# Start of a hybrid encoder step: order of the bias chain, rounding of w_up and w_down, k/v staging buffers

### What is the reference?

```python
h = x
xn = rms(h) * g_mix
b, c, u, q, k, v = split(xn @ w_in)              # 512,512,512,512,128,128
y_conv = b * causal_dwconv3(c * u)
# 64-token chunks; a query sees its chunk, two chunks before, 16 meta rows
s = q @ k.T / 8 + t5_bias(table)                 # 8 q heads, 2 kv heads
p = exp(s - m) / (sum(exp(s - m)) + exp(sink - m))
y_attn = p @ v
h += concat(rms(y_conv)*g1, rms(y_attn)*g2) @ w_out
h += relu(rms(h)*g_mlp @ w_up)**2 @ w_down        # 1024 -> 4096 -> 1024
y = rms(h) * g_fin
# outputs: y of prompt and sample, k/v of the last window, of the meta rows
# and of the sample, conv states
```

### What was edited?

- The loads of table, gmix and the one-hot rows, then x of the meta tile and of tile 0, are issued before all else; the other small loads, the bias chain and the staging of weights follow. From the fifth piece on the weight loads wait for gsk. The last steps of the bias chain wait in the scheduler for all weights.
- gmlp, the zeroing of kzs and kzms and the sample's conv state are issued once the bias chain is done; the sample's caches come after the mixing groups of tiles 0 and 1 and the first four ring loads. The sample's keys are transposed straight into kzs and kzms.
- w_up: float32 loads into idle hidT (4 slots of 1 MB), a copy to bfloat16 on Pool into two idle xh buffers, a store to the scratch.
- w_down: in the first pass the ring load reads the float32 weights with a cast; each buffer is stored to the scratch from the ring.
- k/v outputs go through three staging buffers, the third in gfin, instead of one. There are five V buffers, not six.

```diff
-NRING = 6
+NRING = 5
-        kvst = sb("kvst", [128, 128], F32)
+        kvb = [sb("kvst%d" % i, [128, 128], F32)[:] for i in range(2)] + [gfin[:, 896:1024]]
@@ prep_bias
-            yield from on("sp", lambda e: e.dma_start(out=ohs, in_=oh_d), writes=[r_Sb[0], r_Sb[1]], dma=True)
...
+            while wdone[0] < 16:
+                yield S.now + 0.3
             yield from on("dve", lambda e: e.memset(bias[64:128, :, 0:64], BIG), writes=[r_bias])
@@ stage_weights
+                while n >= 4 and r_gsk.lw is None:
+                    yield S.now + 0.1
                 for k in range(2):
...
+                                  reads=[r_gsk] if n >= 4 else [], writes=[rs[k]], dma=True, chan=("stg", n % 6, k))
@@ v_evac
-                P.add("dve", lambda e: e.tensor_copy(out=kvst[0:n, :], in_=bt[0:n, off:off + 128]), writes=[br, r_kvst])
-                store(dout_ap, kvst[0:n, :], [r_kvst], chan)
+                kv, r_kv = kvb[kvi], r_kvb[kvi]
+                P.add("dve", lambda e: e.tensor_copy(out=kv[0:n, :], in_=bt[0:n, off:off + 128]), writes=[br, r_kv])
+                store(dout_ap, kv[0:n, :], [r_kv], (chan, kvi))
@@ casts -> convert
-            for m in range(2):
-                for i in range(16):
-                    src = (wup_d, wdn_d)[m][i].rearrange("p k c -> p (k c)")
-                    n = 16 * m + i
-                    pr = [r_wsc[(n - 1) // 16][(n - 1) % 16]] if n else r_WOUT
-                    yield from on("pool", lambda e: e.dma_start(out=wsc[m][i], in_=src), reads=pr, writes=[r_wsc[m][i]],
-                                  dma=True)
+            flat = hidT[:].rearrange("p f t -> p (f t)").bitcast(F32)
+            for i in range(16 + 3):
+                if i < 16:
+                    sl = i % 4
+                    src = wup_d[i].rearrange("p k c -> p (k c)")
+                    yield from on("pool", lambda e: e.dma_start(out=flat[:, 2048 * sl:2048 * sl + 2048], in_=src),
+                                  writes=r_hidT[8 * sl:8 * sl + 8], dma=True, chan=("cv", sl))
+                if i >= 3:
+                    n = i - 3
+                    sl, cb, r_cb = n % 4, xh[1][1 + n % 2][:].bitcast(BF16), r_xh[1][1 + n % 2]
+                    yield from on("pool", lambda e: e.tensor_copy(out=cb, in_=flat[:, 2048 * sl:2048 * sl + 2048]),
+                                  reads=r_hidT[8 * sl:8 * sl + 8], writes=[r_cb])
+                    P.add("pool", lambda e: e.dma_start(out=wsc[0][n], in_=cb), reads=[r_cb], writes=[r_wsc[0][n]], dma=True)
                     ring_state["cast"] = n + 1
@@ issue_wload
-            while ring_state["cast"] <= n and n < 32:
+            while n < 16 and ring_state["cast"] <= n:
                 S.step(S.first())
...
+            if 16 <= n < 32:
+                src, rr = wdn_d[i].rearrange("p k c -> p (k c)"), []
+            else:
+                src, rr = wsc[m][i], [r_wsc[m][i]]
+            P.add("pool", lambda e: e.dma_start(out=t[:], in_=src), reads=rr, writes=[r], dma=True, load=True)
@@ take_wload
+            if t is not None:
+                P.add("pool", lambda e: e.dma_start(out=wsc[m][i], in_=t[:]), reads=[r], writes=[r_wsc[m][i]], dma=True)
@@ c_ok
-                if tl.kind == "prompt" and tl.t == 1 and S.alive(sth):
-                    return False
@@ start of the program
-        S.spawn(load_mt())
-        S.spawn(feeder(sups[0], None))
-        wth = S.spawn(stage_weights())
-        prep_small()
-        bth = S.spawn(prep_bias())
-        S.join(wth)
-        prep_late()
-        sample_v()
-        sample_ctx()
-        sth = S.spawn(sample_prep())
-        S.spawn(casts())
+        P.add("sp", lambda e: e.dma_start(out=Sflat[0:32, 0:HLEN], in_=oh_d), writes=[r_Sb[0], r_Sb[1]], dma=True)
+        S.join(*[S.spawn(load_x(tl, s)) for tl, s in ((mt, 0), (tiles[0], 0), (tiles[0], 1))])
+        prep_small()
+        bth = S.spawn(prep_bias())
+        S.spawn(load_mt())
+        S.spawn(feeder(sups[0], None))
+        S.spawn(stage_weights())
+        S.spawn(late())
+        sth = []
+        S.spawn(convert())
         run_main([], mix_groups(mt, "qc"))
...
         for _ in range(4):
             issue_wload()
+        sample_v()
+        sth.append(S.spawn(sample_prep()))
```

More of the change, by code:

```diff
@@ L435, in build @@
         r_kzs = [Res("kzs%d" % a) for a in range(2)]
-        kzms = [sb("kzms%d" % a, [128, 2, 17], BF16) for a in range(2)]
+        kzms = [sb("kzms%d" % a, [128, 2, 32], BF16) for a in range(2)]
         r_kzms = [Res("kzms%d" % a) for a in range(2)]
@@ L494, in build @@
         table = sb("table", [32, 8], F32)
-        kvst = sb("kvst", [128, 128], F32)
-        r_kvst = Res("kvst")
+        kvb = [sb("kvst%d" % i, [128, 128], F32)[:] for i in range(2)] + [gfin[:, 896:1024]]
+        r_kvb = [Res("kvst%d" % i) for i in range(3)]
         r_small = {n: Res("g_" + n) for n in ("table", "gmix", "convw", "gout", "gmlp", "t15", "snk")}
@@ L506, in prep_small @@
         def prep_small():
-            for n, tl, src in (("gmix", gmix, gmix_d), ("table", table, table_d),
-                               ("t15", t15, table_d[15:16, :].partition_broadcast(128)),
+            for n, tl, src in (("t15", t15, table_d[15:16, :].partition_broadcast(128)),
                                ("snk", snk, sinks_d.partition_broadcast(128)), ("convw", convw, convw_d),
@@ L560, in stage_weights @@
                     yield S.now + 0.1
+                while n >= 4 and r_gsk.lw is None:
+                    yield S.now + 0.1
                 for k in range(2):
-                    yield from on("pool", lambda e: e.dma_start(out=stg[k][:, 0:w], in_=src[:, k, :]), writes=[rs[k]],
-                                  dma=True, chan=("stg", n % 6, k))
+                    yield from on("pool", lambda e: e.dma_start(out=stg[k][:, 0:w], in_=src[:, k, :]),
+                                  reads=[r_gsk] if n >= 4 else [], writes=[rs[k]], dma=True, chan=("stg", n % 6, k))
                 sths.append(S.spawn(scale(n, dst, rw, g, rg, [stg[k][:, 0:w] for k in range(2)], rs)))
@@ L685, in k_evac @@
                 if tl.last:
-                    P.add("dve", lambda e: e.tensor_copy(out=kvst[:], in_=bt[:, 128:256]), writes=[br, r_kvst])
-                    store(pk_d, kvst[:], [r_kvst], "pk")
+                    P.add("dve", lambda e: e.tensor_copy(out=kvb[0], in_=bt[:, 128:256]), writes=[br, r_kvb[0]])
+                    store(pk_d, kvb[0], [r_kvb[0]], "pk")
             elif tl.kind == "meta":
@@ L691, in k_evac @@
                                                          in_=bt[g * 64:(g + 1) * 64, 0:16]), writes=[br, r_kzm])
-                P.add("dve", lambda e: e.tensor_copy(out=kvst[:, 0:16], in_=bt[:, 0:16]), writes=[br, r_kvst])
-                store(pmk_d, kvst[:, 0:16], [r_kvst], "pmk")
+                P.add("dve", lambda e: e.tensor_copy(out=kvb[0][:, 0:16], in_=bt[:, 0:16]), writes=[br, r_kvb[0]])
+                store(pmk_d, kvb[0][:, 0:16], [r_kvb[0]], "pmk")
             else:
@@ L699, in k_evac @@
                               writes=[br, r_kzs[a]])
-                P.add("dve", lambda e: e.tensor_copy(out=kvst[:, 0:64], in_=bt[:, 0:64]), writes=[br, r_kvst])
-                store(sk_d, kvst[:, 0:64], [r_kvst], "sk")
+                P.add("dve", lambda e: e.tensor_copy(out=kvb[0][:, 0:64], in_=bt[:, 0:64]), writes=[br, r_kvb[0]])
+                store(sk_d, kvb[0][:, 0:64], [r_kvb[0]], "sk")
         def v_block(tl, bt, br, off, c0, n):
@@ L707, in v_block, with v_evac @@
                       reads=[r_WIN[0][k]] + tl.rx, writes=[br])
-        def v_evac(bt, br, off, n, dst, dst_r, dout_ap, chan):
+        def v_evac(bt, br, off, n, dst, dst_r, dout_ap, chan, kvi=1):
             src = bt[0:n, off:off + 128].rearrange("p (g c) -> p g c", g=2)
@@ L758, in g_q3v @@
                     for a in range(2):
-                        v_evac(bt, br, 256 + 128 * a, 32, vview(Vsn[a], 32), r_Vsn[a], sv_d[32 * a:32 * a + 32, :], "sv")
+                        v_evac(bt, br, 256 + 128 * a, 32, vview(Vsn[a], 32), r_Vsn[a], sv_d[32 * a:32 * a + 32, :], "sv", 1 + a)
             def seg(t, j0):
@@ L844, in stage_D @@
                 yield S.now + 0.3
-            while S.alive(bth) or (tl.kind == "sample" and S.alive(sth)):
+            while S.alive(bth) or (tl.kind == "sample" and S.alive(sth[0])):
                 yield S.now + 0.3
@@ L992, in spill @@
             yield from on("sp", lambda e: e.dma_start(out=gfin[:], in_=gfin_d.partition_broadcast(128)),
-                          writes=[r_xv] + r_Vsw + r_Vsn + r_VmTs[0] + r_VmTs[1], dma=True)
+                          writes=[r_xv, r_kvb[2]] + r_Vsw + r_Vsn + r_VmTs[0] + r_VmTs[1], dma=True)
         def finale():
@@ L1023, in build, with convert @@
         ring_state = {"pending": [], "left": 32 * NS, "n": 0, "cast": 0}
-        def casts():
+        def convert():
             while wdone[0] < 16:
                 yield S.now + 0.3
-            for m in range(2):
```

(61 more changed lines are left out.)

### Where does the old version spend its time?

How to read it: one execution, slowest core, us unless ns; L and a number is a source line. 1 busy time by engine, 2 the same in 40 slices (tenths; PEclk the granted TensorE clock), 3 DMA queues, 4 the chain that set the end, 5 groups by cost and what they waited for, 6 DMA issues and landing times.

```text
span 3029.9 us, 74057 instructions; the slowest of 8 cores (3003.1 to 3029.9 us)
## 1 busy us (share of the span) xinstructions
PE 2747.4 (91%) x20388; PEld 1879.3 (62%) x20388; DVE 1462.4 (48%) x3022; ACT 1403.2 (46%) x3543; POOL 337.2 (11%) x639
## 2 busy tenths in 40 slices
PE   0547889999999999999999999999999999999998
PEld 0423665757666675767567575757667576666757
DVE  1743554636364463726355363635546363644611
ACT  2335336264554627354453636445362645445260
POOL 4101101010101101010101101010010101011010
PEclk9878999999999999999999999999999999999999
DMA  9578955454636546464645646463655646464553
GB/s 247 107 127 144 149 153 142 120 184 109 202 100 181 135 118 192 103 197 107 195 105 138 182 110 181 110 203 100 168 145 114 189 107 199 99 186 132 122 159 109
DMA packets 391145, 444.62 MB, mean 147 GB/s; under 512 B 300152, under 2 KB 301552, under 8 KB 390736
## 3 DMA queue, kind: packets, MB, share of 16 engines
q0 software_dynamic: 82816, 299.05, 35.4%
q1 hardware_dynamic: 307920, 140.84, 21.0%
HBM read 352.71 MB, written 51.74 MB: 133 GB/s over the span
## 4 chain that ended last, share of the span: by engine, by line
PE 82%; DMA 6%; DVE 5%; ACT 2%; issue 2%; SPq 2%; DVEq 0%; ACTq 0%; POOLq 0%
PE p_bank L1077 28%; PE p_bank L1127 26%; PE p_bank L663 15%; PE p_bank L973 6%; PE p_bank L936 3%; PE p_bank L884 2%; DMA s_h1nT<-s_xsb 2%; DMA s_xsT<-s_xsb 2%; DMA s_ring<-wup_s 1%; DMA s_PT<-s_Pn 1%; PE p_bank L705 1%; DVE s_xsb L625 1%; DVE s_xh L977 1%; DVE s_xh L1134 1%; SPq L534 1%
## 5 line engine op out<-in xcount | busy, mean ns | idle before, releaser
L1127 PE MATMUL p_bank<-s_ring,s_hidT 128*128 128x256 bf16 x8192 | 964.5, 273 | 48.6 <-DVE s_xh L1134 40.2
L1077 PE MATMUL p_bank<-s_h1nT,s_ring 128*128 128x512 bf16 x4096 | 927.8, 382 | 56.2 <-DMA s_h1nT<-s_xsb 34.6
L1127 PEld LDWEIGHTS p_bank<-s_ring,s_hidT 128*128 128x128 bf16 x8192 | 794.4, 98 | 194.7 <-issue 61.0
L1077 PEld LDWEIGHTS p_bank<-s_h1nT,s_ring 128*128 128x128 bf16 x4096 | 397.1, 98 | 518.8 <-issue 84.4
L663 PE MATMUL p_bank<-s_xsT,s_WIN 128*128 128x256 bf16 (+1 forms) x4488 | 533.5, 272 | 22.6 <-DMA s_xsT<-s_xsb 22.6
L663 PEld LDWEIGHTS p_bank<-s_xsT,s_WIN 128*128 128x128 bf16 x4488 | 434.0, 99 | 118.8 <-issue 26.0
L1061 ACT ACTIVATE p_bank<-p_bank 128x512 f32<-128x512 f32 x528 | 304.0, 576 | 97.6 <-PE p_bank L1077 73.1
L1062 ACT ACTIVATE s_hidT<-p_bank 128x512 bf16<-128x512 f32 x512 | 305.8, 597 | 47.9 <-ACT p_bank L1061 1.1
L898 ACT ACTIVATE s_Sb<-s_Sb,s_st 128x273 f32<-128x273 f32 (+1 forms) x528 | 269.0, 512 | 99.1 <-DVE s_st L890 55.6
L1048 POOL DMA_DIRECT2D s_ring<-wdn_s x256 | 136.5, 533 | 1360.2 <-PE p_bank L1127 736.4
L616 ACT ACTIVATE s_xsb<-s_xh 128x1024 bf16<-128x1024 f32 (+2 forms) x130 | 136.7, 1052 | 271.6 <-DVE s_xh L977 192.7
(11 more groups left out here) (120 smaller groups left out, 1763.5 us busy)
## 6 DMA issues: line engine op xcount, KB each, us to landing
s_ring<-wup_s POOLq DMA_DIRECT2D x256, 512.0 KB, 4.7
s_ring<-wdn_s POOLq DMA_DIRECT2D x256, 512.0 KB, 4.1
s_xh<-xp SPq DMA_DIRECT2D x64, 512.0 KB, 7.1
yp<-s_xh SPq DMA_DIRECT2D x64, 512.0 KB, 4.6
wup_s<-wup POOLq DMA_DIRECT2D x16, 512.0 KB, 5.8
wdn_s<-wdn POOLq DMA_DIRECT2D x16, 512.0 KB, 7.2
s_hidT<-win POOLq DMA_DIRECT2D x16, 384.0 KB, 10.8
s_hidT<-wout POOLq DMA_DIRECT2D x8, 512.0 KB, 20.5
```

The lines of the kernel that those rows point to most:

```text
L1077: P.add("pe", lambda e: e.matmul(bt[:], lhsT=wt[:, k, (f % 2) * 128:(f % 2) * 128 + 128], rhs=h1nT[:, k, :], start=(k == 0), stop=(k == 7) ...
L1127: P.add("pe", lambda e: e.matmul(o, lhsT=hidT[:, f, 128 * b:128 * b + 128], rhs=wt[:, k, :], start=(f == 0 and b % 2 == 0), stop=(f == 31 ...
```

### How fast was the old version?

| | |
|---|---|
| median, lowest, highest of 3 runs | 3042.39, 3033.63, 3274.39 us |
| profiled execution, its time and its span | 3031.48, 3029.9 us |
| PE busy | 2747.4 us, 91% |
| first L1077 matmuls of pass 1 in the chain | 211.55 us |
| those of pass 2 | 442.36 us |
| first L1127 matmuls of pass 1 in the chain | 323.46 us |
| PE busy, 0 to 25, 25 to 50, 50 to 75 us | 0, 5.28, 0.08 us |
| DMA, the same stretches | 243, 232, 268 GB/s |
| DMA share, 250 to 300, 300 to 360 us | 1.02, 1.04 |
| PE busy, 540 to 720 us | 176.11 of 180 us |
| median landing of a ring load of w_up, of w_down (all passes) | 4.7, 4.1 us |

### What did the forecast say?

From the second MLP pass on TensorE was taken to bound the kernel, so only the first 442 us could win: 27 (start) + 22 (up half) - 6 (down half) = 43 us off 3,038, giving 2,995 us, between 2,950 and 3,035.

### Did it help?

The edit cost 2.4% of the run time.

The changed kernel takes 3113.07 us (median), the kernel before 3040.06 us in the same comparison: ratio 1.0235, 95% interval 1.0216 to 1.0253. It is slower, against a forecast of 2,995 us between 2,950 and 3,035 us. Medians are of all runs and ratios of the fast ones alone, because in some executions the cores of one die show a lower granted clock and take longer; of such a profile (experiment 1) only the other die is read. The profiled execution took 3113.55 us, its slowest core spans 3112.0 us.

The account below looks back on a forecast made before the run.

Parts of the forecast that it names:

- the bias chain and the staging buffers: Start: bias chain first, gmlp later and separate buffers; TensorE's main stream starts near 52 us, about 27 us saved.
- the four attention blocks behind it keep their length: After the start: no change in length, since w_up's loads and stores fill the DMA engines as the old casts did.
- 6 us lost in the down half: First MLP pass, down half: w_down's casts come back as float32 ring loads with their stores, 6 us lost.
- The up half's gain: First MLP pass, up half: the w_down casts, some 115 us, leave it; 22 us saved.
- pass 2, which the forecast called untouched: MLP passes from the second on: bound by TensorE and left as they are, 172 us a pass.
- The rival that was named: Down half: Pool's in-order queue holds ring loads back, DMA-bound 181 us instead of 119, ending at 3,073 us; slower 0.06.

Follow-up runs that it names:

- experiment 1: The changed kernel with each first-pass store of a w_down ring buffer issued two tiles earlier; ratio to the kernel before 1.0113 (1.0048 to 1.0178).

### Why was the prediction wrong?

The kernel became slower, by 2.35%, because both new ways of making bfloat16 weights put DMA work in front of something that was waiting: w_up's loads delay the attention transposes of the start, and w_down's stores delay the ring loads of the first two passes. Each costs about 1.6%. With w_up put back to the old casts the ratio to the kernel before falls from 1.0235 to 1.0077, with w_down put back to 1.0078, with both put back to 0.996 (0.9937 to 0.9982).

**Right: the bias chain and the staging buffers.** The forecast took the stand of SyncE's queue at the bias loads and VectorE's 29.0 us wait for one staging buffer off the path, and let the main stream of TensorE start at 52 us instead of 79 us. It starts at 55.52 us, and that wait is gone. With both weights by the old casts, this is the part that is left: the MLP begins at 194.8 us instead of 212.6 us (times of stretches here are medians of the eight cores), a gain of 18 us against 27 forecast; part of it goes again in the first down half, which there takes 114.3 us instead of 106.1.

**Wrong, the first failed step: "the four attention blocks behind it keep their length".** It took the new way of w_up as equal in load to the old casts because both would fill the DMA engines; it did not ask how much stands in flight. The old casts did not fill them (busy 0.69 to 0.77 in each 25 us from 100 to 200 us), and they went one at a time; the new way keeps up to four loads of 1 MB and their stores in flight. The first two attention transposes then land in 20.1 and 24.8 us instead of 3.1 to 4.9 us for the first three before, and the second of them stands in the chain with its 24.83 us. The MLP begins at 240.6 us in place of the 186 us that 27 us less would have meant; with w_up put back to casts it begins at 195.4 us, so this step alone costs 45 us. That it is the depth, the landings in the traces show, over all eight cores from 75 to 215 us, sorted by the transfers of 384 KB or more that had been issued and not landed when the transpose was issued. In the kernel before 57 of 64 attention transposes stand beside at most 512 KB and land in 4.9 us (median). In the changed kernel 22 of 56 do, and land in 3.8 us; 29 stand beside 2.5 MB or more, and land in 20.7 us. And with only one load in flight they land in 4.3 us (median) and the MLP begins at 203.4 us. But then the conversion lasts until 265 us instead of 212, hidT is not free, and the up half takes 139.6 us instead of 86.7: 3118.36 us in all. The old chain of casts, 16 times about 6 us, has neither fault. The chain before already had the sign: one attention transpose of 17.13 us at 135.90 us, where four ring loads of 512 KB were being issued, and the first pass's two x transposes of about 24 us beside casts and ring loads.

The Trainium skill, "DMA: Bandwidth & Descriptors", section "Queues, rings and completion order", says that each DMA engine takes turns between the queue rows that have work, a packet at a time. That would let a transpose in between bulk loads but make it pay a turn for each of its packets. It does not explain the depth: Pool's transfers are one queue in the profile (q0), SyncE's another (q1), and by turns between two queues one would expect a transpose to pay much the same beside one load as beside four, where 4.3 us and 20 to 25 us were measured. No run here shows the turns themselves, and why depth delays a transpose stays open.

**Wrong in size, the second failed step: "6 us lost in the down half".** The up half's gain was about right: 101.4 to 86.7 us, 15 us in the median and 25 us on the profiled cores, 22 forecast. (The forecast read the halves before from the profiled core, 111.8 and 119.1 us, the longest of the eight.) The down half grew from 106.1 to 146.4 us, 40 us, and pass 2, which the forecast called untouched, from 171.4 to 192.6 us. The forecast counted bytes and treated the store of each buffer as one more transfer. In fact Pool's list has load, store, load, store; each load fills the buffer whose store was issued just before, so it waits for that landing (7.5 us in the median), and the next store stands behind it in the list. On the profiled core all 16 such loads, the first four of pass 2 among them, begin 2.5 to 3.1 us after that landing, 4 to 32 us after the matmuls that last used the buffer. A round takes about 10.5 us, where the down half of before used a buffer every 6.6 us (106.1 / 16). The ring of four buffers is drained, and pass 2 begins with loads that no longer run ahead: two of them, 8.39 and 8.81 us, stand in its chain. On the profiled cores TensorE is idle for 19.6 us of pass 2, before for 3.0 us, and busy for 174.3 us instead of 168.7, at a granted clock of 0.94 instead of 0.98. With the stores issued two tiles earlier and nothing else moved (w_up by casts in both) the down half falls from 146.1 to 124.2 us and pass 2 from 191.6 to 171.2 us. So the order costs 22 us of the 40 in the down half and the 21 us of pass 2; the other 18 us stay.

The Trainium skill, "DMA: Bandwidth & Descriptors", section "Anatomy of one DMA — SWDGE (gpsimd) path", says that DMA engines do not wait on semaphores, the issuing sequencer does. The trace agrees: Pool is idle 9.4 to 10.6 us ahead of each of the three such loads shown in its timeline, and no store goes out in that time.

**The rival that was named.** The forecast's way to be slower had Pool's in-order queue hold the ring loads back, and priced the down half at 181 us as bound by DMA; it got 6% with all other slower cases. The queue was the right place. For the greater part the reason was not bytes: the DMA engines were busy 0.66 of that half, and 0.97 of it once the stores went out earlier. The 18 us that then remain over the kernel before fit the bytes; no run takes them apart. And this rival had no price for what w_up does to the start, 45 us.

**Open.** Passes 3 to 15 are 12 us longer in the median of the changed kernel and of the one with w_up put back, and at most 5 us in the others that were run; nothing here isolates it, and the eight cores of the kernel before alone spread over 26 us (2265.3 to 2291.8 us). In the kernel with w_down in the casts the down half is still 10 us above the one before, with both weights in the casts 8 us; no run explains it.

### To carry to other kernels

A transfer that is taken off one DMA chain is priced by what stands in flight beside the small transfers on the critical path, not by the busy share of the engines: here casts one at a time left the start 45 us shorter than up to four loads at a time. In a queue that issues in order, a write-back of a ring buffer must go out well before the load that reuses the buffer; issued just before it, each load paid the landing of a store here, 7.5 us. A chain in which single prefetch loads appear between short runs of matmuls says that the ring has lost its lead, whatever its number of buffers.

### What was not expected of the hardware?

- A DMA transpose that lands in 3 to 5 us took 20 to 32 us beside 3 MB or more in flight (profiled core, 75 to 155 us), and its issue alone held SyncE's queue for up to 17.3 us.
- A 1 MB float32 piece becomes 512 KB of bfloat16 in 5.6 to 6.0 us (medians) as one cast DMA from HBM to HBM; by way of SBUF it takes a load of 7.1 us, 1.9 us of Pool and a store of 3.0 us, with one load in flight.
- Pool's copy of 128x2048 elements from float32 to bfloat16 took 1.89 to 2.01 us on the profiled cores.
